# LN2 of an encoder layer: GpSimd multiplies and shifts three of the eight row tiles, ScalarE's queue stores them, and no tile has its bias added by a DMA

## The chip, the cores and the metric

The kernel runs on one core of one Trainium2 chip. The metric is the device time in microseconds (us) of one execution, the median over runs. A core has TensorE (PE, matmuls), VectorE (DVE), ScalarE (ACT), GpSimd (POOL) and SyncE (SP), which here only issues DMAs. Each engine works through its own list of instructions in order; they wait for each other by semaphores. DMAs are issued on SyncE's, ScalarE's or GpSimd's queue and are carried out by 16 DMA engines.

## What is computed

One post-norm encoder layer over 512 tokens of 2048 channels in float32. Two branches (neighbourhood attention and mLSTM) are mixed and projected, added to the input and normalised (LN1); a ConvGLU of width 5504 follows, is added and normalised again (LN2). The change is in the last lines only:

```python
def layer_norm(x, g, b):
    xf = x.astype(jnp.float32)
    mu = jnp.mean(xf, axis=-1, keepdims=True)
    var = jnp.mean(jnp.square(xf - mu), axis=-1, keepdims=True)
    y = (xf - mu) * lax.rsqrt(var + LN_EPS)
    return (y * g + b).astype(x.dtype)
...
        f = conv_glu(x, ffn_w_up[l], ffn_conv_w[l], ffn_conv_b[l], ffn_w_down[l])
        x = layer_norm(DEEPNORM_ALPHA * x + f, ln2_g[l], ln2_b[l])
    return x
```

The vectors ln2_g and ln2_b hold one value per channel (2048), used for every token.

## The kernel before

The float32 products are made of pairs of a high and a low part, and the large matmuls by a scheme of seven products for four quadrants. The last stage, the down projection of the ConvGLU, runs in eight steps (`N_STEPS`) of seven products. Its results are added up in eight tiles `racc[h][n]`, which hold the residual from the start. Tile (h, n) is one half h of the tokens (two groups t of 128, on the 128 partitions) by 512 channels n, so 128 partitions x 1024 float32 = 512 KB. In the lists of instructions they are racc_183 for (0, 0), racc_184 for (0, 1), and so on to racc_190 for (1, 3).

As soon as a tile is complete, VectorE takes its statistics (`stats`, L2301). The last products give the tiles (1, 3), (0, 3) and, behind the very last matmul, (1, 2) (`c21_down`, L2296). Then LN2 ends the kernel:

- `half_norm(h)` on VectorE (L2348 to L2354) makes mean and variance, ScalarE takes the square root (L1473), VectorE the reciprocal and minus the mean times it (`nmu`).
- ScalarE scales and centres the tiles of the half with two activations each (L1478), in the order n = 0 to 3, and raises `hn_rows` once per tile.
- `y_rows(h, n)` on VectorE multiplies the tile by `g2b` (L2360) and adds `b2b` (L2365). Both vectors lie in SBUF on all partitions, 128x2048, loaded by two DMAs on GpSimd's queue (L917) while the last products run. The multiply of (0, 0) stands between the two calls of `half_norm`, the other tiles behind the second.
- For the tiles (0, 0) and (0, 1) (`BIAS_DMAS = 2`) VectorE only multiplies. GpSimd's queue then issues a DMA that adds ln2_b from memory onto the tile (L920), and when it has landed ScalarE's queue stores the tile (L1483). The other six tiles are stored by SyncE's queue as VectorE finishes them (L658). SyncE waits for all eight stores.

The order is written out by hand; no scheduler has a part in it.

Of the kernel before, what the change touches and what calls it, by code (L numbers as in the profile page):

```python
# [22 lines left out]
ALU = mybir.AluOpType  # L23
AX = mybir.AxisListType

P = 128
# [16 lines left out]
ML_H = 4  # L43
# [53 lines left out]
W_GROUPS = 2  # L97
# [6 lines left out]
NGROUP = 4  # L104
# [4 lines left out]
T_W = 8 * W_STEPS  # L109
T_UP = T_W + 3 * FB  # L110
N_LEFT = 6
BIAS_DMAS = 2
N_STEPS = 2 * NGROUP
PIECES = ((0, 2), (2, 2), (4, 1))
REGION_AT = (168, 178, 144, 154, 188)
# [57 lines left out]
def build(nc, x, w_in, na_rpb, ml_conv_w, ml_conv_b, ml_igate_b, ml_fgate_b, ml_norm_w, w_bna, w_bml,  # L173
          w_out, ln1_g, ln1_b, w_up, ffn_conv_w, ffn_conv_b, w_down, ln2_g, ln2_b, consts, out):
    ctx = ExitStack()
    with ctx:
# [3 lines left out]
        def sb(name, shape, offset, dt=F32):  # L180
            return nc.alloc_sbuf_tensor_at(name, shape, dt, offset=ARENA + int(offset))

        def sem(name):
            return ctx.enter_context(nc.semaphore(name))
# [101 lines left out]
        racc = [[sb(f"racc{h}{n}", [P, 2, 512], at * K) for n, at in enumerate(row)] for h, row in enumerate(RES_AT)]  # L286
        g2b = sb("g2b", [P, D], 64 * K)
        b2b = sb("b2b", [P, D], 80 * K)
# [132 lines left out]
        def out_rows(h, n):  # L421
            return out[0, 2 * h * P:(2 * h + 2) * P, n * 512:(n + 1) * 512].rearrange("(t p) c -> p t c", p=P)
# [8 lines left out]
        def strips(ap):  # L431
# [11 lines left out]
        a_op_in = [sem(f"a_op_in{n}") for n in range(7)]  # L443
# [13 lines left out]
        s = {n: sem(n) for n in names}  # L457
# [6 lines left out]
                  "g_formed": ("wg_lo_done", 2), "g_hi": ("gate_rows", 2), "g_lo": ("cols_ps", 1), "g_used": ("par_done", 1),  # L464
                  "g_seed": ("wg_hi_done", 2), "g_p5": ("em_row", 1), "g_u2": ("exp_fx", 1), "g_u3": ("log_fx", 1),
                  "g_low": ("neg_fx", 1), "g_c22": ("rows_a", 1), "g_c12": ("cols_done", 1), "g_na_sum": ("par_ps", 1),
                  "g_ml_sum": ("pool_set", 5), "y_gated": ("std_done", ML_H), "g_na_sg": ("rmask_done", 4), "g_ml_sg": ("var_done", 4)}
        s.update({n: s[first] for n, (first, _) in LATER.items()})
        FROM = {n: count for n, (_, count) in LATER.items()}


# [22 lines left out]
        def _(sp):  # L494
# [157 lines left out]
            for step in range(N_STEPS):  # L652
                down_quadrants(step)

            for k in range(BIAS_DMAS, 8):
                h, n = k // 4, k % 4
                sp.wait_ge(s["y_rows"], k + 1)
                sp.dma_start(out_rows(h, n), racc[h][n][:, :, :]).then_inc(s["out_done"], 16)  # L658
            sp.wait_ge(s["out_done"], 16 * 8)
# [3 lines left out]
        def _(pool):  # L663
# [160 lines left out]
            for i, o in enumerate(OPS):  # L824
# [5 lines left out]
                           accum_op=ALU.add).then_inc(t1_in[0], 16)  # L830
            n, q12 = N_W + 1, quad[0][1][:, :, :]
# [6 lines left out]
            for c in range(4):  # L838
                pool.wait_ge(s["hn_cols_a"], c + 1)
                pool.wait_ge(s["hn_cols_v"], c + 1)  # L840
                for a in range(2):
                    cs = slice(a * 1024 + c * LN_COLS, a * 1024 + (c + 1) * LN_COLS)
# [72 lines left out]
            for i, (tile, src) in enumerate(((g2b, ln2_g), (b2b, ln2_b))):  # L915
                pool.wait_ge(s["op_used"], piece(N_STEPS - 1, i, 2) + 1)
                pool.dma_start(tile[:, :], bass.AP(src.tensor, 0, [[0, P], [1, D]])).then_inc(s["gb_bc"], 16)  # L917
            for n in range(BIAS_DMAS):
                pool.wait_ge(s["y_rows"], n + 1)
                pool.dma_start(racc[0][n][:, :, :], bass.AP(ln2_b.tensor, n * 512, [[0, P], [0, 2], [1, 512]]),  # L920
                               accum_op=ALU.add).then_inc(a_op_in[n], 16)


        @block.scalar
        def _(act):
# [8 lines left out]
            for n, (kb, blocks) in enumerate(X_PIECES):  # L934
                cs = slice(kb * P, (kb + blocks) * P)
# [246 lines left out]
            for step in range(GS):  # L1182
                for i in range(7):
                    n = 7 * step + i
# [286 lines left out]
            for h in range(2):  # L1471
# [3 lines left out]
                for n in range(4):  # L1475
# [2 lines left out]
                        e = nc.scalar.activation(racc[h][n][:, t, :], racc[h][n][:, t, :], ACT.Identity, scale=rstd[:, tt:tt + 1],  # L1478
                                                 bias=nmu[:, tt:tt + 1])
                    e.then_inc(s["hn_rows"], 1)  # L1480
            for n in range(BIAS_DMAS):
                act.wait_ge(a_op_in[n], 16 * (W_GROUPS + NGROUP + 1))
                act.dma_start(out_rows(0, n), racc[0][n][:, :, :]).then_inc(s["out_done"], 16)  # L1483


        @block.vector
        def _(dve):
# [369 lines left out]
            for step in range(GS):  # L1857
                for i in range(7):
                    n = 7 * step + i
# [27 lines left out]
            link = Chain(dve, s["link_mg"])  # L1887
# [24 lines left out]
            for n, (m, _, _) in enumerate(BRANCH):  # L1912
                lo(U_MG, n + HL)
                if n % 8 == 3 and n > 8:
                    pair_lo(n // 8 - 1)
                if n == LAST_UNIT[m] and m < KB - 1:
                    mix(m)
                    if m % 2:
                        pair_sums(m // 2)
# [38 lines left out]
            link = Chain(dve, s["link_wo"])  # L1958
# [386 lines left out]
            def half_norm(h):  # L2345

                for t in range(2 * h, 2 * h + 2):
                    ins = nc.vector.bn_aggr(mv[:, t, :], st[:, t, :, :].rearrange("p a b -> p (a b)"))  # L2348
                link(ins)
                ts = slice(2 * h, 2 * h + 2)  # L2350
                nc.vector.tensor_scalar(veps[:, ts], mv[:, ts, 1], EPS, None, ALU.add).then_inc(s["ln_var"], 1)
                dve.wait_ge(s["ln_std"], 1 + h + 1)
                link(nc.vector.reciprocal(rstd[:, ts], rstd[:, ts]))
                nc.vector.scalar_tensor_tensor(nmu[:, ts], mv[:, ts, 0], -1.0, rstd[:, ts], ALU.mult, ALU.mult).then_inc(s["ln_hn"], 1)  # L2354

            def y_rows(h, n):
                cs = slice(n * 512, (n + 1) * 512)
                r = racc[h][n][:, :, :]
                dve.wait_ge(s["hn_rows"], 4 * h + n + 1)
                scaled = nc.vector.tensor_tensor(r, r, g2b[:, cs].unsqueeze(1).to_broadcast([P, 2, 512]), ALU.mult)  # L2360
                if h == 0 and n < BIAS_DMAS:
                    scaled.then_inc(s["y_rows"], 1)
                    return
                link(scaled)
                nc.vector.tensor_tensor(r, r, b2b[:, cs].unsqueeze(1).to_broadcast([P, 2, 512]), ALU.add).then_inc(s["y_rows"], 1)  # L2365

            half_norm(0)
# [1 line left out]
            stats(1, 2, s["c21_done"], N_C + N_STEPS)  # L2369
            dve.wait_ge(s["gb_bc"], 32)  # L2370
            y_rows(0, 0)
            half_norm(1)
            for h, n in ((0, 1), (0, 2), (0, 3), (1, 0), (1, 1), (1, 2), (1, 3)):
                y_rows(h, n)


# [1 line left out]
        def _(pe):  # L2378
# [46 lines left out]
            def x_columns(n):  # L2425
                for kb in range(2 * n, 2 * n + 2):
                    for piece, (first, _) in enumerate(X_PIECES):
                        if kb == first:
                            pe.wait_ge(x_in[piece], 16)
                    if kb >= 4:  # L2430
                        pe.wait_ge(s["xt_lo_done"], kb - 3)
                    for t in range(TT):
                        last = transpose(ps[:, 4 + kb % 4, t * P:(t + 1) * P], x_tok[:, t, kb * P:(kb + 1) * P])
                    last.then_inc(s["xt_ps"], 1)
# [446 lines left out]
```

## Time and profile before

| | us |
|---|---|
| median of 3 runs | 2704.15 (2702.92 to 2704.60) |
| span of the profiled execution, first to last instruction | 2704.2 |
| TensorE busy | 2660.1 (98%) |
| VectorE busy | 2123.9 (79%) |
| ScalarE busy | 1405.4 (52%) |
| GpSimd busy | 282.7 (10%), nearly all of it the issue of DMAs |
| last matmul ends | about 2679.8 |
| last instruction of VectorE ends | 2701.09 |

The execution's own time is this span: the profile shows nothing around it, and it differs from the median by 0.05 us. In the rows below a line such as "2685.43 0.16 DVE L2354 ..." reads: start and duration in us, engine, line of the kernel, operation, tile written <- tiles read, shapes, and in square brackets how long the engine had been idle and who released it. "DMA to landing" is the time from the issue of a transfer to its arrival.

### The profile page before, as it was taken

The numbers are of one execution on the slowest core, as the hardware profiler recorded it, in microseconds if no ns is written. First come the engines' busy times: TensorE is split into PE (matmuls) and PEld (weight loads), VectorE is DVE, ScalarE is ACT, GpSimd is POOL, SyncE is SP. The second block draws the span as 40 slices with busy tenths as digits, with TensorE's granted clock in tenths as the row PEclk, the third lists the DMA queues.
The fourth block names the chain that finished last, engine by engine and source line by source line (L and its number), as shares of the span: only waits on it lengthen the run. The fifth ranks groups of instructions, "written<-read, shape, count | busy, mean of one in ns | idle before, by whom it ended". The sixth has DMA issues, their size and how long they took to land.

```text
span 2704.2 us, 37067 instructions
## 1 busy us (share of the span) xinstructions
PE 2660.1 (98%) x13940; PEld 2266.2 (84%) x13940; DVE 2123.9 (79%) x2723; ACT 1405.4 (52%) x1897; POOL 282.7 (10%) x355
## 2 busy tenths in 40 slices
PE   9999999999999999999989999999999999999996
PEld 7888888888888888888878888888888888888885
DVE  5655656676777777558898999999999997888888
ACT  4544444444555555334466666666666664444444
POOL 2000011110000000011011111111111001000000
PEclk9999999999999999999999999999999999999998
DMA  5333333334776766788636777777777678357453
GB/s 167 90 90 98 95 97 91 99 93 101 195 168 156 170 150 180 229 286 317 228 96 142 196 202 183 213 198 191 197 212 195 170 193 356 130 203 264 159 191 109
DMA packets 516709, 466.33 MB, mean 172 GB/s; under 512 B 15944, under 2 KB 456572, under 8 KB 511808
## 3 DMA queue, kind: packets, MB, share of 16 engines
q1 hardware_dynamic: 417760, 311.53, 37.3%
q0 software_dynamic: 95600, 147.35, 22.3%
q10 hardware_dynamic: 3184, 5.24, 0.5%
q8 instruction: 104, 1.70, 0.2%
q14 instruction: 61, 0.50, 0.1%
HBM read 385.40 MB, written 78.69 MB: 172 GB/s over the span
## 4 chain that ended last, share of the span: by engine, by line
PE 93%; DVE 6%; ACT 1%; DMA 0%; issue 0%; ACTq 0%; DVEq 0%; SPq 0%
PE ps L2739 20%; PE ps L2741 11%; PE ps L2388 9%; PE ps L2626 9%; PE ps L2390 9%; PE ps L2389 9%; PE ps L2679 6%; PE ps L2681 6%; PE ps L2680 6%; PE ps L2627 5%; PE ps L2382 1%; DVE aop L2104 1%; PE ps L2606 1%; PE ps L2586 0%; DVE dw L1956 0%
## 5 line engine op out<-in xcount | busy, mean ns | idle before, releaser
L2739 PE MATMUL ps<-aop,uw 128*128 128x512 f32 x2408 | 604.4, 392 | 2.4 <-DVE aop L2104 1.6
L2739 PEld LDWEIGHTS ps<-aop,uw 128*128 128x128 f32 x2408 | 432.7, 189 | 81.0 <-DVE aop L2104 3.2
L1956 DVE TENSOR_TENSOR uw<-quad,uw 128x1024 fp32r<-128x1024 f32 x300 | 366.4, 1221 | 52.6 <-ACT uw L1278 51.0
L1492 DVE TENSOR_TENSOR wlo<-raw,whi 128x512 fp32r<-128x512 f32 x256 | 175.1, 688 | 274.9 <-ACT whi L932 270.9
L932 ACT ACTIVATE whi<-raw 128x512 fp32r<-128x512 f32 x256 | 159.6, 629 | 408.5 <-PE ps L2390 403.0
L1278 ACT ACTIVATE uw<-quad 128x1024 fp32r<-128x1024 f32 x301 | 318.0, 1056 | 85.0 <-PE ps L2741 74.9
L2741 PEld LDWEIGHTS ps<-aop,uw 128*128 128x128 f32 x2408 | 329.3, 190 | 24.0
L2741 PE MATMUL ps<-aop,uw 128*128 128x256 f32 x2408 | 336.7, 282 | 0.0
L2388 PE MATMUL ps<-x_hl,whi 128*128 128x512 f32 x768 | 305.7, 398 | 1.1 <-DVE wlo L1492 1.1
L2389 PE MATMUL ps<-x_hl,whi 128*128 128x512 f32 x768 | 300.6, 391 | 0.0
L2390 PE MATMUL ps<-x_hl,wlo 128*128 128x512 f32 x768 | 300.4, 391 | 0.0
L1278 ACT ACTIVATE dw<-region 128x1024 fp32r<-128x1024 f32 x168 | 154.3, 919 | 214.0 <-PE ps L2681 200.8
L1783 DVE TENSOR_TENSOR gw<-gq,gw 128x1024 fp32r<-128x1024 f32 x137 | 167.6, 1224 | 84.0 <-ACT gw L1119 75.5
L1956 DVE TENSOR_TENSOR dw<-region,dw 128x1024 fp32r<-128x1024 f32 x168 | 173.2, 1043 | 66.8 <-ACT dw L1278 66.8
L2679 PE MATMUL ps<-dw,aopb 128*128 128x512 f32 x560 | 218.2, 390 | 1.0 <-DVE dw L1956 1.0
L2681 PE MATMUL ps<-dw,aopb 128*128 128x512 f32 x560 | 217.9, 389 | 0.0
L2680 PE MATMUL ps<-dw,aopb 128*128 128x512 f32 x560 | 217.9, 389 | 0.0
L2388 PEld LDWEIGHTS ps<-x_hl,whi 128*128 128x128 f32 x768 | 145.0, 189 | 32.8 <-DVE wlo L1492 2.2
L2390 PEld LDWEIGHTS ps<-x_hl,wlo 128*128 128x128 f32 x768 | 145.0, 189 | 31.2
L2389 PEld LDWEIGHTS ps<-x_hl,whi 128*128 128x128 f32 x768 | 145.2, 189 | 28.5 <-issue 0.2
L1119 ACT ACTIVATE gw<-gq 128x1024 fp32r<-128x1024 f32 x137 | 144.5, 1056 | 45.0 <-PE ps L2627 42.4
L2626 PE MATMUL ps<-x_sum,gw 128*128 128x512 f32 x640 | 160.6, 393 | 1.0 <-ACT ps L1139 0.8
(342 smaller groups left out, 4604.4 us busy)
## 6 DMA issues: line engine op xcount, KB each, us to landing
quad<-in_ffn_w_up SPq DMA_DIRECT2D x172, 512.0 KB, 3.8
raw<-in_w_in SPq DMA_DIRECT2D x192, 256.0 KB, 2.8
region<-in_ffn_w_down SPq DMA_DIRECT2D x32, 1280.0 KB, 9.6
gq<-in_w_in SPq DMA_DIRECT2D x79, 512.0 KB, 3.8
a_dram<-ah SPq DMA_DIRECT2D x20, 1792.0 KB, 9.2
aopb<-a_dram POOLq DMA_DIRECT2D x28, 1280.0 KB, 7.7
quad<-in_ffn_w_up POOLq DMA_DIRECT2D x43, 512.0 KB, 6.7
w_region<-in_w_out SPq DMA_DIRECT2D x16, 1024.0 KB, 8.6
```

The costliest lines, as they stand in the source:

```text
L1278: nc.scalar.activation(dst, src, ACT.Copy).then_inc(s["op_hi"], 1)
L1492: nc.vector.tensor_tensor(wlo[:, k % HL, :], raw[:, k % RAW, :], whi[:, k % HL, :].bitcast(F32), ALU.subtract).then_inc(w_lo_ready, 1)
L1956: nc.vector.tensor_tensor(w[:, 1, :, :], src, w[:, 0, :, :].bitcast(F32), ALU.subtract).then_inc(s["op_lo"], 1)
L2388: mm(o, a_hi, b_hi, start=first, stop=False)
L2389: mm(o, a_hi, b_lo, start=False, stop=False)
L2390: return mm(o, a_lo, b_hi, start=False, stop=last)
L2626: return mm(bank_halves(bank), gw(n)[:, 0, k, :], a, start=i < 2 and k == 0, stop=False, skip_group_check=True)
L2679: mm(o, a_hi, b_hi, start=first, stop=False, skip_group_check=True)
L2680: mm(o, a_hi, b_lo, start=False, stop=False, skip_group_check=True)
L2681: return mm(o, a_lo, b_hi, start=False, stop=last, skip_group_check=True)
L2739: return mm(ps[:, bank, :], uw[:, n % 3, 0, k, :], a.rearrange("p h t -> p (h t)"), start=i < 2 and k == 0, stop=False, skip_group_check=True)
L2741: return mm(ps[:, bank, 0:256], uw[:, n % 3, 1, k, :], a[:, 0, :], start=False, stop=k == 7, skip_group_check=True)
```

## The change

Three tiles, `Y_POOL`, get both the multiply and the add on GpSimd, and ScalarE's queue stores them. The other five, `Y_VECTOR`, get both on VectorE, and SyncE's queue stores them. The two accumulating DMAs are gone. GpSimd's add waits for its own multiply by `y_half`, and ScalarE's stores wait for `y_pool`; both names are given to semaphores that an earlier stage has used, hence the counts that they start from.

```diff
-BIAS_DMAS = 2
+Y_VECTOR = ((0, 0), (0, 2), (1, 0), (1, 2), (1, 3))
+Y_POOL = ((0, 1), (0, 3), (1, 1))
...
-            for k in range(BIAS_DMAS, 8):
-                h, n = k // 4, k % 4
+            for k, (h, n) in enumerate(Y_VECTOR):
                 sp.wait_ge(s["y_rows"], k + 1)
                 sp.dma_start(out_rows(h, n), racc[h][n][:, :, :]).then_inc(s["out_done"], 16)
...
-            for n in range(BIAS_DMAS):
-                pool.wait_ge(s["y_rows"], n + 1)
-                pool.dma_start(racc[0][n][:, :, :], bass.AP(ln2_b.tensor, n * 512, [[0, P], [0, 2], [1, 512]]),
-                               accum_op=ALU.add).then_inc(a_op_in[n], 16)
+            pool.wait_ge(s["gb_bc"], 32)
+            for k, (h, n) in enumerate(Y_POOL):
+                cs = slice(n * 512, (n + 1) * 512)
+                r = racc[h][n][:, :, :]
+                pool.wait_ge(s["hn_rows"], 4 * h + n + 1)
+                nc.gpsimd.tensor_tensor(r, r, g2b[:, cs].unsqueeze(1).to_broadcast([P, 2, 512]), ALU.mult).then_inc(s["y_half"], 1)
+                pool.wait_ge(s["y_half"], FROM["y_half"] + k + 1)
+                nc.gpsimd.tensor_tensor(r, r, b2b[:, cs].unsqueeze(1).to_broadcast([P, 2, 512]), ALU.add).then_inc(s["y_pool"], 1)
...
-            for n in range(BIAS_DMAS):
-                act.wait_ge(a_op_in[n], 16 * (W_GROUPS + NGROUP + 1))
-                act.dma_start(out_rows(0, n), racc[0][n][:, :, :]).then_inc(s["out_done"], 16)
+            for k, (h, n) in enumerate(Y_POOL):
+                act.wait_ge(s["y_pool"], FROM["y_pool"] + k + 1)
+                act.dma_start(out_rows(h, n), racc[h][n][:, :, :]).then_inc(s["out_done"], 16)
...
-                scaled = nc.vector.tensor_tensor(r, r, g2b[:, cs].unsqueeze(1).to_broadcast([P, 2, 512]), ALU.mult)
-                if h == 0 and n < BIAS_DMAS:
-                    scaled.then_inc(s["y_rows"], 1)
-                    return
-                link(scaled)
+                link(nc.vector.tensor_tensor(r, r, g2b[:, cs].unsqueeze(1).to_broadcast([P, 2, 512]), ALU.mult))
                 nc.vector.tensor_tensor(r, r, b2b[:, cs].unsqueeze(1).to_broadcast([P, 2, 512]), ALU.add).then_inc(s["y_rows"], 1)
...
-            for h, n in ((0, 1), (0, 2), (0, 3), (1, 0), (1, 1), (1, 2), (1, 3)):
+            for h, n in Y_VECTOR[1:]:
                 y_rows(h, n)
```

VectorE's list from the first multiply on, before (L2360 multiplies, L2365 adds, L2348 to L2354 are the second `half_norm`):

```order
2308 L2360 TENSOR_TENSOR racc_183<-racc_183,g2b 128x1024
2309 L2348 BN_AGGR mv<-st 128x2 x2
2310 L2351 TENSOR_SCALAR veps<-mv 128x2
2311 L2353 RECIPROCAL rstd<-rstd 128x2
2312 L2354 SCALAR_TENSOR_TENSOR nmu<-mv,rstd 128x2
2313 L2360 TENSOR_TENSOR racc_184<-racc_184,g2b 128x1024
2314 L2360 TENSOR_TENSOR racc_185<-racc_185,g2b 128x1024
2315 L2365 TENSOR_TENSOR racc_185<-racc_185,b2b 128x1024
2316 L2360 TENSOR_TENSOR racc_186<-racc_186,g2b 128x1024
2317 L2365 TENSOR_TENSOR racc_186<-racc_186,b2b 128x1024
```

and the same place after the change, where multiplies have become L2364 and adds L2365:

```order
2308 L2364 TENSOR_TENSOR racc_183<-racc_183,g2b 128x1024
2309 L2365 TENSOR_TENSOR racc_183<-racc_183,b2b 128x1024
2310 L2352 BN_AGGR mv<-st 128x2 x2
2311 L2355 TENSOR_SCALAR veps<-mv 128x2
2312 L2357 RECIPROCAL rstd<-rstd 128x2
2313 L2358 SCALAR_TENSOR_TENSOR nmu<-mv,rstd 128x2
2314 L2364 TENSOR_TENSOR racc_185<-racc_185,g2b 128x1024
2315 L2365 TENSOR_TENSOR racc_185<-racc_185,b2b 128x1024
2316 L2364 TENSOR_TENSOR racc_187<-racc_187,g2b 128x1024
2317 L2365 TENSOR_TENSOR racc_187<-racc_187,b2b 128x1024
```

The add of (0, 0) has moved ahead of the second `half_norm`, and the tiles (0, 1) and (0, 3), racc_184 and racc_186, are gone from the list; further down (1, 1), racc_188, is too.

The end of GpSimd's list, as the difference of the two:

```order
 L917 DMA g2b<-in_ln_g 128x2048
 L917 DMA b2b<-in_ln_b 128x2048
-L920 DMA racc_183<-in_ln_b 128x2x512
-L920 DMA racc_184<-in_ln_b 128x2x512
-L176 UNCONDITIONAL_BRANCH
+L923 TENSOR_TENSOR racc_184<-racc_184,g2b 128x1024
+L925 TENSOR_TENSOR racc_184<-racc_184,b2b 128x1024
+L923 TENSOR_TENSOR racc_186<-racc_186,g2b 128x1024
+L925 TENSOR_TENSOR racc_186<-racc_186,b2b 128x1024
+L923 TENSOR_TENSOR racc_188<-racc_188,g2b 128x1024
+L925 TENSOR_TENSOR racc_188<-racc_188,b2b 128x1024
```

Two DMA issues have made way for six instructions that read and write SBUF.

## Rows read from the trace of the kernel before

**Rows 1.** The page, busy tenths of TensorE in 40 equal slices.

```profile
PE   9999999999999999999989999999999999999996
```

**Rows 2.** Chain of waits from 2684: start us, us, engine, tile, line.

```profile
2685.43 0.16 DVE nmu L2354
2685.59 2.28 DVE racc L2360 x2
2687.89 1.22 DVE racc L2365
2689.11 1.15 DVE racc L2360
2690.26 0.02 issue
2690.28 1.22 DVE racc L2365
...
2699.86 1.23 DVE racc L2365
```

**Rows 3.** Timeline of VectorE, 2678 to 2686.

```profile
2678.52 0.17 DVE L2351 TENSOR_SCALAR veps<-mv 128x2 f32<-128x2 f32 x1
...
2679.16 0.16 DVE L2354 SCALAR_TENSOR_TENSOR nmu<-mv,rstd 128x2 f32<-128x2 f32 x1
...
2682.36 1.23 DVE L2360 TENSOR_TENSOR racc<-racc,g2b 128x1024 f32<-128x1024 f32 x1
...
2683.91 0.17 DVE L2351 TENSOR_SCALAR veps<-mv 128x2 f32<-128x2 f32 x1
2685.23 0.17 DVE L2353 RECIPROCAL rstd<-rstd 128x2 f32<-128x2 f32 x1 [1.14 <-ACT rstd L1473]
```

**Rows 4.** Groups by line, VectorE, 2678 to 2704: busy us, mean ns.

```profile
L2360 DVE TENSOR_TENSOR racc<-racc,g2b 128x1024 f32<-128x1024 f32 x8 | 9.7, 1218 | 0.0
L2365 DVE TENSOR_TENSOR racc<-racc,b2b 128x1024 f32<-128x1024 f32 x6 | 7.3, 1224 | 0.2
```

**Rows 5.** Timeline of ScalarE, 2679 to 2692.

```profile
2679.35 5.75 ACT L1478 ACTIVATE racc<-racc,nmu,rstd 128x512 f32<-128x512 f32 x8 [0.43 <-DVE nmu L2354]
2685.01 0.19 ACT L1473 ACTIVATE rstd<-veps 128x2 f32<-128x2 f32 x1
2685.62 5.04 ACT L1478 ACTIVATE racc<-racc,nmu,rstd 128x512 f32<-128x512 f32 x7 [0.43 <-DVE nmu L2354]
```

**Rows 6.** Timeline of GpSimd and VectorE, 1385 to 1393.

```profile
1385.87 1.22 DVE L1956 TENSOR_TENSOR uw<-quad,uw 128x1024 fp32r<-128x1024 f32 x1
1387.01 1.28 DVE L2030 BATCH_NORM_STATS2 st<-res 128x6 f32<-128x512 f32 x2
1387.26 2.40 POOL L835 TENSOR_TENSOR uw<-quad,uw 128x1024 fp32r<-128x1024 f32 x1 [31.94 <-DVE uw L1956]
...
1388.32 1.22 DVE L2025 TENSOR_TENSOR res<-res,ps 128x1024 f32<-128x1024 f32 x1
1389.57 1.29 DVE L2030 BATCH_NORM_STATS2 st<-res 128x6 f32<-128x512 f32 x2
1389.63 2.39 POOL L837 TENSOR_TENSOR quad<-quad,quad 128x1024 f32<-128x1024 f32 x1
...
1391.56 0.49 DVE L2080 TENSOR_SCALAR veps<-mv 128x4 f32<-128x4 f32 x1
```

**Rows 7.** Single lines: duration ns min/median/max, first and last start us.

```profile
L1729 DVE TENSOR_SCALAR smax<-smax x16: 169/170/171, 411.4 to 683.0; 128x4 f32<-128x4 f32 x16
...
L835 POOLq MODIFY_POOL_CONFIG  x2: 705/705/705, 1354.6 to 1354.7; - x2
```

**Rows 8.** Load of b2b: timeline of GpSimd, and issues (median us to landing).

```profile
2644.68 0.55 POOL L917 DMA_DIRECT2D b2b<-in_ln_b  x1 [6.30 <-PE ps L2681]
...
b2b<-in_ln_b POOLq DMA_DIRECT2D x1, 1024.0 KB, 4.8
```

**Rows 9.** Stores of SyncE's queue, L658: issue time ns, then landing.

```profile
L658 SPq DMA_DIRECT2D out<-racc x6: 372/372/384, 2689.1 to 2701.1; - x6
...
DMA to landing us min/median/max: 2.7/5.2/6.0
```

**Rows 10.** Windows: busy us of each engine, PEclk, DMA share, GB/s.

```profile
2694.00:2696.00 2.00, 0.00 (x0) 0.00 (x0) 1.97 (x2) 0.00 (x0) 0.00 (x0) 0.50 1.05 409
```

More of the change, by code:

```diff
@@ L466, in build @@
                   "g_low": ("neg_fx", 1), "g_c22": ("rows_a", 1), "g_c12": ("cols_done", 1), "g_na_sum": ("par_ps", 1),
-                  "g_ml_sum": ("pool_set", 5), "y_gated": ("std_done", ML_H), "g_na_sg": ("rmask_done", 4), "g_ml_sg": ("var_done", 4)}
+                  "g_ml_sum": ("pool_set", 5), "y_gated": ("std_done", ML_H), "y_pool": ("e_done", 4 * ML_H), "y_half": ("smx_done", 16), "g_na_sg": ("rmask_done", 4), "g_ml_sg": ("var_done", 4)}
         s.update({n: s[first] for n, (first, _) in LATER.items()})
```

## The prediction, on record before the changed kernel ran

> **What bounds the kernel now.** I read the page first: TensorE is busy in all 40 slices, so nearly all of the 2704.2 us is matmul work which this change does not touch [rows 1]. Only what runs after the last matmul can answer to it, so I went on to the chain of waits over the last 20 us, then to the timelines of VectorE, ScalarE and GpSimd there. The reader is to see in the chain that from 2685.59 on it lies wholly on VectorE: L2360 (multiply) and L2365 (add), one behind the other without a gap, to 2699.86 + 1.23 = 2701.09 [rows 2]. VectorE does eight multiplies of 1.22 us and six adds of 1.22 us there [rows 4]; a tile with both costs 2.39 us (2687.89 to 2690.28, add to add) [rows 2]. Behind the last add come the last store, 2.7 us from issue to landing [rows 9], and the end of the program: 2704.2 - 2701.09 = 3.1 us. ScalarE is not late: its eight activations of the first half run 2679.35 to 2685.10, 0.71 us apart, and those of the second from 2685.62 [rows 5]. The DMA engines are full at 409 GB/s at 2694 to 2696 [rows 10], but the store of a 0.52 MB tile needs 1.28 us at that rate, and VectorE delivers one per 2.39 us. The backlog comes from the two bias transfers and the stores held behind them.
>
> **The change, part by part.** The profiled execution's span, 2704.2 us, and the median of the runs, 2704.15, agree, so I add to the span and nothing for what lies around it. Everything up to 2682.36, the start of the first multiply [rows 3], is instruction for instruction as before.
>
> Removed from VectorE: the multiplies of (0, 1), (0, 3) and (1, 1) and the adds of the last two; added: the add of (0, 0), which a DMA did. Fourteen instructions become ten, five tiles of 2.39. The add of (0, 0) now stands ahead of the second half_norm: its L2351 moves from 2683.91 to 2685.16 [rows 3]. Before, this pass waited for ScalarE until 2685.23 anyway [rows 3]. From L2351 to the next activation are 0.83 us in the first half (2678.52 to 2679.35) [rows 3, 5], so the second half's activations start at 2685.99, not 2685.62: 0.37 us later, and with them L2360 of tile (0, 2), at 2685.9. Four more tiles of 2.39 end at 2695.5, against 2701.09. ScalarE keeps ahead: (1, 3) is ready at 2685.99 + 8 x 0.71 = 2691.7, wanted at 2693.1.
>
> Added to GpSimd: six tensor_tensor of 128x1024. The two that the trace has took 2.40 and 2.39 us [rows 6]. Tile (0, 1) is ready at 2679.35 + 4 x 0.71 + the tail of one activation = 2682.3; GpSimd started 0.17 us behind the end of the VectorE instruction that released it (1387.09 to 1387.26) [rows 6], so 2682.45. Each add waits for its own multiply, three times 0.17 at most. Alone the chain is 6 x 2.40 + 0.5 = 14.9 us and ends at 2697.35. The last store, now on ScalarE's queue and behind no activation any more, adds the same 3.1 us: 2700.5.
>
> Costs I put at nothing. The wait for the vectors g2b and b2b: b2b is issued at 2644.68 and lands 4.8 us later [rows 8], 33 us early. The code load of GpSimd: its MODIFY_POOL_CONFIG, 2 x 0.71 us, ran at 1354.6, long before the instruction that it stood for at 1387.26 [rows 7]; should there be one more, GpSimd is idle from 2645.2 to 2682 and hides it. If it stood behind the wait it would cost 1.4. The Trainium skill, "GPSIMD Engine Reference", section 2.1, has some 6 us for the first call to freshly loaded code; no row here shows that time by itself, and the same 37 us would hide it. The stores: the SP queue gets five, in the order of VectorE's tiles; ScalarE's three stand behind all its activations, as the two did, and hold nothing up. Eight tiles at 1.28 us are 10.2 us of transfer, begun some 4 us earlier than now; the two accumulating transfers on GpSimd's queue, the only other traffic, are gone.
>
> What remains is the unknown: whether VectorE and GpSimd can do this side by side. Here VectorE's instructions read two tensors in SBUF each (the tile and g2b or b2b), and so do GpSimd's. In 2704 us GpSimd has two such instructions. Beside them VectorE ran BATCH_NORM_STATS2, with one SBUF input, at its usual 1.29 us for two, and L2025, whose second input is in PSUM, at its usual 1.22 [rows 6]. But L2080, a TENSOR_SCALAR from SBUF to SBUF of 128x4, took 491 ns, and ended at 1392.05, when GpSimd's L837 (1389.63 + 2.39 = 1392.02) had ended [rows 6]; sixteen of the same size elsewhere took 169 to 171 ns [rows 7]. So there is something that the two engines share, it isn't shared by halves (the small instruction stood to the end of the big one), and VectorE needs it in some forms and not in others. A form with two SBUF tensors never met a GpSimd tensor_tensor. Bounds: nothing (2700.5), or every one of VectorE's ten excludes every one of GpSimd's six.
>
> In the serial case the work adds up. From 2682.36: 5 x 2.39 = 12.0 on VectorE, 6 x 2.40 = 14.4 on GpSimd, 0.3 for the small L2351 and L2354, which have to find a gap too: 26.7, to 2709.1, and 3.1 behind it: **2712.2 us**. Who goes first changes which engine ends last, not the sum. ScalarE's second half is then late (L2351 waits for GpSimd as L2080 did), but GpSimd has its second tile meanwhile. To this, 12 handovers of up to 0.17 give at most +2.0; a VectorE instruction that is already set up when it is let through may save some 0.15 (L2080 ended 0.03 behind L837, where it takes 0.17), ten times 0.15: -1.5. So 2710.7 to 2714.2 by itself.
>
> I take the serial end. The nearest row in operation, L2025, speaks for the other; but it differs in just the thing that would need a second way into SBUF, and the one row where the engines met over something shared shows a full stop. The Trainium skill, "SBUF — State Buffer", section "Who interferes with whom", states that a VectorE instruction with two SBUF inputs contends with a GpSimd instruction that reads SBUF, and that the later one waits to the other's end. The trace agrees on the manner, by L2080; that a tensor_tensor is caught no run here shows. By that rule the sum is 2712.2, without it 2700.5 to 2700.8.
>
> **The rivals.** (A) Side by side, the other sign: two-tensor instructions do not exclude each other. Only L2351 is held, as the row of L2080 shows: it comes at 2685.16 in the middle of GpSimd's second instruction, which ends at 2687.4. From the end of L2351 to the next VectorE tile are 0.65 us (2678.69 to 2679.34, by L2354's end) [rows 3], so tile (0, 2) starts at 2688.1, four tiles end at 2697.7, and the kernel at 2700.8; GpSimd's chain gives 2700.5. That is 3.4 us faster. For it: L2025 and the statistics, not slowed [rows 6]. Against: they read one SBUF tensor. It decides if the multiplies at L2364 keep 1.22 us while GpSimd works.
>
> (B) Partial: the two get through in turns of less than an instruction, or only one of GpSimd's two input streams is caught. VectorE and GpSimd then overlap for about half of the 11.7 us that separate A from the serial case: about 2706.5, slower by 2.4. For it: nothing in the rows but that a two-tensor form is unseen; against: L2080's full stop.
>
> (C) GpSimd's chain is the bound and has costs that I don't see (a start-up of each wait above 0.17, slower instructions with a broadcast input): each 0.1 us on an instruction is 0.6 at the end, in A 2701 to 2703. It is in A's range.
>
> That the change doesn't do what it says I exclude: the order of instructions has the six on GpSimd and the ten on VectorE.
>
> **How the numbers follow.** Serial 0.60, A with C 0.25, B 0.15. The time is that of the likeliest, 2712.2, own range 2710.7 to 2714.2. The range over the cases must take in A, as 0.25 is more than 2 in 10: 2700.3 to 2714.2. A measurement of this kernel tells 0.2% (5.4 us) from no change. Below 2698.7 only a gain that no case has: 0.03. From 2698.7 to 2709.6: A and nearly all of B, 0.36. Above: the serial case and a rest of B, 0.61.
>
> **What would show it.** In the timeline of the last 25 us: instructions at L2364 and L2365 longer than 1.22 us while GpSimd's L923 and L925 run, or these longer than 2.40, with ends that coincide with the other engine's ends; the sum of both engines' undisturbed times near the whole stretch; ScalarE's second half starting near 2690 and not near 2686. The prediction is wrong if the long durations are absent: then VectorE ends near 2697.7 and I mistook a form for a rule. It is wrong in another way if the last GpSimd add ends more than 3 us behind VectorE, with the last store alone on ScalarE's queue.

## The result and the profile after

The changed kernel takes 2710.59 us (median of 11 runs, 2708.77 to 2712.07), the kernel before 2704.49 (11 runs, 2702.92 to 2705.61). The ratio is 1.0022, 95% interval [1.0014, 1.0031]: slower by 6.1 us (3.8 to 8.4). The profiled execution took 2708.77 us, with a span of 2707.2. That is not what I had assumed of the kernel before, where I wrote that nothing lies around the span: in all 193 executions for which both are on record, 83 of them of the kernel before, the time is 1.5 to 1.6 us longer than the span. That the span 2704.2 and the median 2704.15 agreed was chance.

To compare two traces I take the end stretch T, from the start of the first gamma multiply on VectorE to the end of the span. Everything in front of it is the same list of instructions (from e6 on with a few copies on ScalarE more), but it doesn't take the same time in each execution: over the twelve profiles of this study that multiply starts between 2679.03 and 2682.68. T leaves this scatter out, and no cost of a change hides in front of it: from the end of the last matmul, as the profile has it, to the first multiply are 2.61 to 2.67 us in all twelve. Before, T was 2704.2 - 2682.36 = 21.84 us [rows 3]. After, it is 2707.2 - 2679.27 = 27.93. The difference is 6.1 us, as in the medians. How exact that is, their interval leaves open.

VectorE's timeline after (start us, duration, line, operation; L2364 multiplies, L2365 adds, L2355 and L2358 are the small instructions of `half_norm`) answers to rows 3 and 4:

```profile
2679.27 1.22 DVE L2364 TENSOR_TENSOR racc<-racc,g2b 128x1024 f32<-128x1024 f32 x1
2680.53 3.25 DVE L2365 TENSOR_TENSOR racc<-racc,b2b 128x1024 f32<-128x1024 f32 x1
...
2684.11 1.90 DVE L2355 TENSOR_SCALAR veps<-mv 128x2 f32<-128x2 f32 x1
...
2686.47 1.82 DVE L2358 SCALAR_TENSOR_TENSOR nmu<-mv,rstd 128x2 f32<-128x2 f32 x1
2688.22 1.21 DVE L2364 TENSOR_TENSOR racc<-racc,g2b 128x1024 f32<-128x1024 f32 x1
2689.46 3.26 DVE L2365 TENSOR_TENSOR racc<-racc,b2b 128x1024 f32<-128x1024 f32 x1
2692.64 3.36 DVE L2364 TENSOR_TENSOR racc<-racc,g2b 128x1024 f32<-128x1024 f32 x1
2696.04 3.25 DVE L2365 TENSOR_TENSOR racc<-racc,b2b 128x1024 f32<-128x1024 f32 x1
2699.21 1.21 DVE L2364 TENSOR_TENSOR racc<-racc,g2b 128x1024 f32<-128x1024 f32 x1
...
2702.84 1.22 DVE L2365 TENSOR_TENSOR racc<-racc,b2b 128x1024 f32<-128x1024 f32 x1
```

GpSimd's timeline over the same stretch:

```profile
2679.37 3.33 POOL L923 TENSOR_TENSOR racc<-racc,g2b 128x1024 f32<-128x1024 f32 x1 [37.20 <-ACT racc L1482]
2682.78 3.19 POOL L925 TENSOR_TENSOR racc<-racc,b2b 128x1024 f32<-128x1024 f32 x1
2685.94 2.34 POOL L923 TENSOR_TENSOR racc<-racc,g2b 128x1024 f32<-128x1024 f32 x1
2688.36 3.28 POOL L925 TENSOR_TENSOR racc<-racc,b2b 128x1024 f32<-128x1024 f32 x1
2691.59 3.33 POOL L923 TENSOR_TENSOR racc<-racc,g2b 128x1024 f32<-128x1024 f32 x1
2695.00 3.20 POOL L925 TENSOR_TENSOR racc<-racc,b2b 128x1024 f32<-128x1024 f32 x1
```

Read the two together, by the ends. VectorE's multiply ends at 2680.49; GpSimd's first instruction, begun at 2679.37, ends 2.21 us later, at 2682.70; VectorE's add, begun at 2680.53, ends 1.08 us after that, at 2683.78; GpSimd's second ends 2.19 later again. They take turns. Even the 128x2 instructions wait: L2358 ends at 2688.29 with GpSimd's third at 2688.28. From 2699.2 on GpSimd is done, and VectorE is back at 1.22. VectorE's six long instructions are 2.03, 1.73, 1.66, 2.04, 2.14 and 2.03 us over their undisturbed times, 11.6 together, one for each of GpSimd's six. Undisturbed, VectorE's new list makes T = 3.53 + 4 x 2.39 + 3.1 = 16.2 us (3.53 is the first tile with the second `half_norm` in e1 below, from 2679.03 to 2682.56); with 11.6 it is 27.8.

The chain of waits confirms what is late: it is VectorE again.

```profile
2680.53 3.25 DVE racc L2365
...
2684.11 1.91 DVE veps L2355
...
2686.47 1.82 DVE nmu L2358
```

### The profile page after: what moved, and what is told of

It is laid out like the page before. It is cut to its first block, busy times and chain, and to the rows that moved or that the text cites. A ratio compares the mean times of both kernels' runs of the same rounds, so it can differ in the third digit from the quotient of the medians.

```text
span 2707.2 us, 37068 instructions
## 1 busy us (share of the span) xinstructions
PE 2656.4 (98%) x13940; PEld 2263.6 (84%) x13940; DVE 2131.1 (79%) x2719; ACT 1405.8 (52%) x1897; POOL 299.8 (11%) x359
## 4 chain that ended last, share of the span: by engine, by line
PE 93%; DVE 6%; ACT 1%; DMA 0%; issue 0%; ACTq 0%; DVEq 0%; SPq 0%
PE ps L2739 20%; PE ps L2741 11%; PE ps L2388 9%; PE ps L2626 9%; PE ps L2390 9%; PE ps L2389 9%; PE ps L2679 6%; PE ps L2681 6%; PE ps L2680 6%; PE ps L2627 5%; PE ps L2382 1%; DVE aop L2108 1%; PE ps L2606 1%; DVE racc L2365 0%; PE ps L2586 0%
```

## The experiments

All are edits of the changed kernel. Times are medians beside the kernel before on the same chip, where it took 2704.50 us beside e1, e2, e4 and e6, 2704.56 beside e3, e5, e7 and e8 (31 runs each) and 2704.19 beside e9 and e10 (21 runs). In the medians hardly a difference of 2 us can be read. Each T comes from a single profile, so that 0.3 us can be read in it is an estimate. What supports it: for each of the eleven kernels, T and the median differ from those of the kernel before by the same amount to within 0.5 us.

| kernel | T, us | median, us | ratio to before, interval |
|---|---|---|---|
| before | 21.8 | 2704.5 | |
| changed: three tiles on GpSimd | 27.9 | 2710.59 | 1.0022 [1.0014, 1.0031] |
| e1: none | 23.5 | 2706.45 | 1.0008 [0.9998, 1.0018] |
| e2: one | 24.9 | 2707.41 | 1.0012 [1.0002, 1.0022] |
| e3: two | 26.1 | 2708.68 | 1.0016 [1.0006, 1.0025] |
| e4: GpSimd only writes | 18.3 | 2701.02 | 0.9989 [0.9979, 0.9998] |
| e5: GpSimd reads one tensor | 22.9 | 2705.6 | 1.0005 [0.9995, 1.0014] |
| e6: VectorE's second input in PSUM | 19.3 | 2702.03 | 0.9993 [0.9983, 1.0002] |
| e7: and the statistics too | 18.3 | 2701.12 | 0.9989 [0.9979, 0.9999] |
| e8: and GpSimd starts a tile earlier | 17.4 | 2699.94 | 0.9983 [0.9974, 0.9993] |
| e9: e5 and e6 together | 20.6 | 2703.43 | 0.9997 [0.9987, 1.0007] |
| e10: e8, two copies later | 17.3 | 2700.11 | 0.9985 [0.9976, 0.9994] |

**How many tiles (e1, e2, e3).**

```diff
-Y_VECTOR = ((0, 0), (0, 2), (1, 0), (1, 2), (1, 3))
-Y_POOL = ((0, 1), (0, 3), (1, 1))
+Y_POOL = ()                     # e1, all eight in Y_VECTOR
+Y_POOL = ((0, 1),)              # e2
+Y_POOL = ((0, 1), (0, 3))       # e3
```

> All eight tiles on VectorE (16 multiplies and adds), GpSimd does nothing, no bias DMA. I give the end stretch T, from the start of the first multiply to the end of the span: 21.8 us in the kernel before, 27.9 in the changed one. Both theories (exclusion between the engines, or GpSimd instructions that are just slow for another reason) expect no instruction over 1.23 us and T = 3.5 + 7 x 2.39 + 3.1 = 23.4, so 1.5 us over the kernel before. If moving the add of the first tile ahead of the second half_norm, or dropping the DMAs, were itself a cost, T would be well over 24.

> GpSimd has only tile (0, 1), VectorE the other seven. Exclusion: GpSimd's two instructions of about 2.2 us each take their time out of VectorE's, which loses two instructions of its own: T between 24 and 25.4, slower than all eight on VectorE by about 1 to 2. Engines side by side: T = 21.0, 0.8 faster than the kernel before.

> GpSimd has tiles (0, 1) and (0, 3), VectorE six. The end stretch T (first multiply to end of span) was 23.5 us with no tile on GpSimd, 24.9 with one, 27.9 with three. Exclusion: each tile gives VectorE back 2.39 and takes 2 x 2.2 less what falls into VectorE's waiting, so T between the two neighbours, 26 to 27, and no tile is worth moving. Rival, a fixed cost of having GpSimd in at all: T would fall back towards 24.

T is 23.5 with none, then 24.9, 26.1, 27.9: each tile moved to GpSimd costs 1.2 to 1.9 us instead of giving back the 2.39 that VectorE no longer spends on it. e1 came out at its sum, and e2 and e3 lie within the ranges that exclusion gave. e1 also clears the rest of the change: with GpSimd idle no instruction of VectorE was over 1.23 us, and the price of two tiles' adds on VectorE in place of the bias DMAs is the 1.6 us of that sum: two adds, 2.5 us, less the shorter wait for ScalarE's square root (0.27 us, where it was 1.14 [rows 3]).

**What GpSimd has to do to be in the way (e4, e5, e9).**

```diff
-                nc.gpsimd.tensor_tensor(r, r, g2b[:, cs]..., ALU.mult).then_inc(s["y_half"], 1)
+                pool.wait_ge(s["y_pool"], FROM["y_pool"] + k)                              # e4
+                spare = region[REGIONS[N_STEPS - 1][0]][:, 0:5, :]
+                nc.gpsimd.memset(spare, 0.0).then_inc(s["y_half"], 1)                      # e4
+                nc.gpsimd.tensor_scalar(r, r, 1.0, None, ALU.mult).then_inc(s["y_half"], 1)   # e5, e9
...
```

The adds are replaced in the same way.

> As the changed kernel, but GpSimd's six instructions are memsets of 128x2560 on a spare tile, which write SBUF and read nothing (gamma and beta are left off the three tiles). They should take some 2.3 us each. Exclusion on the way by which VectorE reads its second tensor: multiplies and adds stay at 1.22, T about 18 to 20, and only the small TENSOR_SCALAR may be held. If instead any GpSimd instruction on SBUF slows VectorE: instructions of 3.2 us as in the changed kernel, T about 28.

GpSimd's six memsets took 2.23 us each, about as long as its tensor_tensor. VectorE's timeline beside them:

```profile
2679.30 1.22 DVE L2366 TENSOR_TENSOR racc<-racc,g2b 128x1024 f32<-128x1024 f32 x1
2680.55 1.22 DVE L2367 TENSOR_TENSOR racc<-racc,b2b 128x1024 f32<-128x1024 f32 x1
...
2682.11 1.79 DVE L2357 TENSOR_SCALAR veps<-mv 128x2 f32<-128x2 f32 x1
...
2684.37 0.16 DVE L2360 SCALAR_TENSOR_TENSOR nmu<-mv,rstd 128x2 f32<-128x2 f32 x1
```

and GpSimd's second memset there:

```profile
2681.65 2.23 POOL L927 MEMSET region<- 128x2560 f32 x1
```

The instructions with two SBUF inputs are free, large and small. The TENSOR_SCALAR is not: it ends at 2683.90, with the memset (2683.88). So there are two kinds of conflict: an instruction with two inputs in SBUF is held only beside a GpSimd instruction that reads, a TENSOR_SCALAR from SBUF to SBUF also beside one that only writes. Size and one input alone don't decide: RECIPROCAL (128x2) and BATCH_NORM_AGGREGATE (128x24 to 128x2), also from SBUF to SBUF, kept 0.17 and 0.37 us in the changed kernel in the middle of GpSimd's instructions (2686.28 and 2683.71).

> As the changed kernel, but GpSimd's six are tensor_scalar in place (times 1, plus 0): one tensor read instead of two, and g2b and b2b are read by VectorE alone (gamma and beta are left off the three tiles). Exclusion whenever GpSimd reads SBUF at all: VectorE's multiplies and adds are still held to the end of GpSimd's instructions, so over 1.22 us, and T = 12 to 13 plus six times GpSimd's undisturbed time plus 3. Rival, that the two meet over the vectors g2b and b2b, or only where GpSimd has two inputs: VectorE at 1.22 throughout.

VectorE was held, so one read is enough, and the vectors g2b and b2b have no part in it. But it was not held to the end of GpSimd's instructions, as the expectation had it. Its multiplies took 2.06 us where they met them, 0.84 too long, while GpSimd's own instructions took 2.77 to 3.73 us. One pair, VectorE's line and GpSimd's:

```profile
2689.76 2.06 DVE L2364 TENSOR_TENSOR racc<-racc,g2b 128x1024 f32<-128x1024 f32 x1
```

```profile
2689.15 3.33 POOL L923 TENSOR_SCALAR racc<-racc 128x1024 f32<-128x1024 f32 x1
```

The multiply ends at 2691.82, GpSimd's instruction at 2692.48. With its sum for whole instructions the expectation would have had T at 12.5 + 6 x 2.77 + 3 = 32; it was 22.9, and GpSimd's chain, not VectorE's, sets it. e9 was made for this.

> The one-read instructions of e5 on GpSimd together with VectorE's second input from PSUM as in e6 (gamma and beta are left off the three tiles). It gives the undisturbed time of GpSimd's tensor_scalar. In e5 VectorE was held for only 0.7 to 0.85 us behind instructions of 2.8 to 3.7 us. If the way is given back when GpSimd has read its input, and not at the end of its instruction, the undisturbed time is well above 1 us, some 2.3 to 2.8, all six are equal, and VectorE is at 1.22 throughout. If VectorE was held to GpSimd's end in e5 after all, the undisturbed time would be 1 us or less.

With VectorE's second input in PSUM all ten are at 1.21 or 1.22, and GpSimd's tensor_scalar shows its undisturbed time:

```profile
2682.41 2.79 POOL L923 TENSOR_SCALAR racc<-racc 128x1024 f32<-128x1024 f32 x1 [37.73 <-ACT racc L1490]
2685.29 2.77 POOL L925 TENSOR_SCALAR racc<-racc 128x1024 f32<-128x1024 f32 x1
```

Two small instructions are still held: L2363 is the TENSOR_SCALAR from SBUF to SBUF, L2366 reads two tensors in SBUF:

```profile
2684.58 0.65 DVE L2363 TENSOR_SCALAR veps<-mv 128x2 f32<-128x2 f32 x1
...
2685.70 0.64 DVE L2366 SCALAR_TENSOR_TENSOR nmu<-mv,rstd 128x2 f32<-128x2 f32 x1
```

L2363 ends at 2685.23, when GpSimd's first instruction has ended (2685.20). L2366 ends at 2686.34, only 1.05 us into GpSimd's second, which goes on to 2688.06. So a two-input instruction is let in long before GpSimd's tensor_scalar ends; the end of the instruction, as a rival, is out. That it is let in when GpSimd has read its input is my reading: no row shows the reading by itself. It fits the memsets, which read nothing and hold nothing of this kind, and it would mean that in GpSimd's tensor_tensor the reading lasts nearly to the end (2.2 us of 2.35), which is why the changed kernel looks like a full stop.

**The other side: VectorE reads SBUF once (e6, e7).** ScalarE copies six pieces of 512 channels of g2b and b2b into PSUM banks that the matmuls no longer use.

```diff
+            for tile, n, bank in ((g2b, 0, 6), (b2b, 0, 7), (g2b, 2, 0), (b2b, 2, 1)):
+                nc.scalar.activation(ps[:, bank, :], tile[:, n * 512:(n + 1) * 512], ACT.Copy).then_inc(s["gb_ps"], 1)
...
-                link(nc.vector.tensor_tensor(r, r, g2b[:, cs]..., ALU.mult))
+                link(nc.vector.tensor_tensor(r, r, ps[:, bank, :].unsqueeze(1).to_broadcast([P, 2, 512]), ALU.mult))
...
+                m = ps[:, 2, 0:4].rearrange("p (t c) -> p t c", c=2) if h else mv[:, 0:2, :]     # e7
```

> As the changed kernel, but ScalarE has copied the pieces of g2b and b2b that VectorE needs to free PSUM banks, so VectorE's multiplies and adds read one tensor in SBUF and one in PSUM. GpSimd works as before. Exclusion by the second SBUF input: all of VectorE's ten at 1.22 us, GpSimd's six at 2.4, only the small instructions of half_norm held for 1 to 2 us; T = 18.4 to 20.8, 1 to 3.4 us faster than the kernel before. Rival, a mutual slowing by any SBUF traffic of the two engines or by both working on SBUF tiles: still 3.2 us, T about 27 to 28.

Nothing else has changed for GpSimd, and the long instructions are gone. VectorE:

```profile
2682.60 1.22 DVE L2374 TENSOR_TENSOR racc<-racc,ps 128x1024 f32<-128x1024 f32 x1
...
2684.90 1.80 DVE L2366 SCALAR_TENSOR_TENSOR nmu<-mv,rstd 128x2 f32<-128x2 f32 x1
2686.62 1.21 DVE L2373 TENSOR_TENSOR racc<-racc,ps 128x1024 f32<-128x1024 f32 x1
2687.86 1.22 DVE L2374 TENSOR_TENSOR racc<-racc,ps 128x1024 f32<-128x1024 f32 x1
```

GpSimd:

```profile
2681.90 2.36 POOL L923 TENSOR_TENSOR racc<-racc,g2b 128x1024 f32<-128x1024 f32 x1 [37.70 <-ACT racc L1490]
2684.34 2.33 POOL L925 TENSOR_TENSOR racc<-racc,b2b 128x1024 f32<-128x1024 f32 x1
2686.64 2.36 POOL L923 TENSOR_TENSOR racc<-racc,g2b 128x1024 f32<-128x1024 f32 x1
```

The one instruction of VectorE that still reads two SBUF tensors, of two elements each per partition, waits to 2686.70 for GpSimd's add (2686.67), and ScalarE's second half with it. The TENSOR_SCALAR, L2363, fell between GpSimd's first two instructions (2684.15 to 2684.32) and took 0.17 us.

> e6 with mean and variance of the second half written to PSUM, so the small scalar_tensor_tensor that took 1.80 us there has one SBUF input, and with the last two copies of ScalarE moved behind tile (1, 1). Exclusion by the second SBUF input, whatever the size of the instruction: it is back at 0.16, nothing on VectorE is held any more, VectorE's last add ends 1.7 us earlier, GpSimd's last add then ends last: T about 17.8 to 18.3, against 19.3 in e6. Rival, the small instruction waits for something else: stays at 1.8.

L2367, which is this instruction in e7, took 0.16 us in the middle of GpSimd's add (2683.90 to 2686.25), and so did the TENSOR_SCALAR, which now reads PSUM:

```profile
2684.19 0.16 DVE L2364 TENSOR_SCALAR veps<-ps 128x2 f32<-128x2 f32 x1
...
2684.82 0.16 DVE L2367 SCALAR_TENSOR_TENSOR nmu<-ps,rstd 128x2 f32<-128x2 f32 x1
```

VectorE's last add ended 1.0 us earlier after the first multiply, not 1.7: the two moved copies made it wait 0.66 us for ScalarE. T fell by 0.9, to 18.3; GpSimd's last add, which ends at 2695.75, is now the last instruction.

**A version that beats both kernels (e8, e10).** GpSimd takes (0, 0) in place of (0, 1) and (1, 0) in place of (1, 1), and ScalarE does (1, 1) ahead of (1, 0); the lines below show only the tiles.

```diff
-Y_VECTOR = ((0, 0), (0, 2), (1, 0), (1, 2), (1, 3))
-Y_POOL = ((0, 1), (0, 3), (1, 1))
+Y_VECTOR = ((0, 1), (0, 2), (1, 1), (1, 2), (1, 3))
+Y_POOL = ((0, 0), (0, 3), (1, 0))
```

> e7 with GpSimd's tiles (0, 0), (0, 3), (1, 0), so that it starts 1.4 us earlier, and VectorE's (0, 1), (0, 2), (1, 1), (1, 2), (1, 3). Both engines should end within 1 us of each other: T 16.2 to 17.2, 4.5 to 5.5 us faster than the kernel before (0.17 to 0.2%). If something is still shared, GpSimd's six are over 2.4 us or VectorE's over 1.22, and T stays at 18 or more.

> e8 with ScalarE's last two copies to PSUM behind tile (1, 2) instead of behind (1, 0), where VectorE waited 0.66 us for the tile (1, 2). That wait goes, VectorE's last add ends 0.66 us earlier, on GpSimd nothing changes: T 16.7 against 17.4, 5 us faster than the kernel before. If GpSimd's store is last instead, T stays above 17.

e8 is 4.6 us faster than the kernel before by the medians, ratio 0.9983 [0.9974, 0.9993], 4.4 by T; T, at 17.4, is just above the range expected for it. e10 did what it should on VectorE, whose wait of 0.66 us is gone, and gave 0.1 us in T. The expectation of 16.7 failed; T stayed above 17, as its other case had it. GpSimd's last add ends at 2695.63 and VectorE's at 2695.83; from there 4.2 us are left to the end of the span, not 3.1. The windows of e10 from 2697 (the second last column is the share of the DMA engines, the last GB/s) show why:

```profile
2697.00:2698.00 1.00, 0.00 (x0) 0.00 (x0) 0.00 (x0) 0.00 (x0) 0.00 (x0) 0.50 1.04 406
2698.00:2699.00 1.00, 0.00 (x0) 0.00 (x0) 0.00 (x0) 0.00 (x0) 0.00 (x0) 0.50 1.06 412
```

Two stores of 0.52 MB come at once and share the 16 DMA engines, so 1.1 us of transfer are no longer hidden. The other kernels agree. The closer the last instructions of the two engines end, the more is left behind the later one: 4.36 us at 0.05 us apart (e6), 4.17 at 0.20 (e10), 3.95 at 0.46 (e7), 3.48 at 0.97 (e4 and e8), and 3.1 where one engine ends alone (changed kernel, e1, e2, e3, e5, e9). Between e8 and e10 the medians tell nothing (2699.94 and 2700.11).

## Why the prediction was right, and where it was off

- **The place.** What stands behind the last matmul sets the difference: 6.1 us by the medians, 6.1 by T. Right.
- **The exclusion, taken at 0.60.** Right, and shown from both sides: by e6 and e7, where VectorE's second input was in PSUM, and by e4, where GpSimd did not read. The row that carried the choice, L2080 [rows 6], was the right one for the manner, but e4 shows that it is the other kind of conflict: a TENSOR_SCALAR is held beside a GpSimd instruction that only writes, too. That a tensor_tensor is held did not follow from it. It was a guess by resemblance, with the Trainium skill, "SBUF — State Buffer", section "Who interferes with whom", on its side. That section's rule on who contends holds here (e6 against the changed kernel). That the later one waits to the other's end does not hold for the form with two inputs: in e9 such an instruction ended 1.05 us into a GpSimd instruction of 2.77. The measurement decides.
- **The size of the serial sum.** From the first multiply to VectorE's last add I had 26.7 us; it was 24.79. Laid end to end, each from the end of the other engine's, VectorE's ten long instructions took 11.5 us of it, where I had 12.0, GpSimd's six 13.3, where I had 14.4, and the small ones nothing of their own, where I had 0.3. The main term at fault is the whole 2.40 us for each GpSimd instruction: it ended 2.2 us after VectorE's (once 2.31). A large VectorE instruction that was held ended 1.08 us after GpSimd's, not 1.22. I had a saving on VectorE's side, up to 1.5 us, as possible and did not take it into the forecast; the one on GpSimd's side I did not see.
- **The absolute time.** 2712.2 was forecast, 2710.59 measured, 0.1 below the range that I gave the serial case by itself (2710.7 to 2714.2); the stated range holds it because it reaches down to side by side. Three errors stand in the forecast. The sum is 1.9 us too long. The end stretch starts at 2682.36, 1.3 later than in a median execution of the changed kernel (2709.0 - 27.93 = 2681.07). And nothing stands for what lies around the span, 1.6 us. So 2712.2 - 1.9 - 1.3 + 1.6 = 2710.6: that the last two nearly cancel is luck, and the absolute time proves no more than T does. As a difference the forecast was 8.05 us, and it was 6.1.
- **The small instructions.** I gave them 0.3 us and had L2351 wait in the second half. Two of the six holds are on them (L2355, L2358), 3.4 us of 11.6. ScalarE's second half started at 2688.33, 9.1 us after the first multiply, where I had it near 2690, 7.6 us after.
- **Rivals.** Side by side (0.25): the six long rows of VectorE in the changed kernel, and the ends that coincide, speak against it. It forecast 2700.8 for a kernel without exclusion; the nearest to that are e6, with one hold left, at 2702.03, and e7, with none, at 2701.12. Partial (0.15): the full waits speak against it. GpSimd's chain as the bound (C): its last add ended 5.9 us before VectorE's, and beside an undisturbed VectorE its instructions with a broadcast input took 2.35 us (e6). Costs put at nothing (the load of the vectors, a code load, the stores): in order, no time is seen for them; the last stores landed 2.7 to 2.9 us after issue.
- **The chances.** "Slower by over 0.2%" at 0.61: the ratio is 1.0022, so only just, and its interval, from 1.0014, doesn't settle it.

## What to carry to other kernels

Before work is moved from VectorE to GpSimd, list for both what each instruction reads: a VectorE instruction with two inputs in SBUF and a GpSimd instruction that reads SBUF take turns, and since GpSimd needs 2.35 us for what VectorE does in 1.22, each tile moved made this kernel slower. A TENSOR_SCALAR from SBUF to SBUF belongs on the list too. With VectorE's second input in PSUM the same split gained: 2.6 us by T in e6, and 3.5 in e7, where the interval of the medians just leaves out no gain (up to 0.9999). And look at the smallest instructions on the chain: one of 128x2 waits as long as one of 128x1024.

## What the runs showed that I had not expected

- GpSimd's tensor_scalar of 128x1024, one input, takes 2.77 us, longer than its tensor_tensor with two, 2.35 (e9, e6). Yet it holds VectorE's two-input instructions for less: they ended 1.05 us into it. Why it takes longer stays open.
- There are two kinds of hold on VectorE: with two SBUF inputs, for a part of GpSimd's instruction that I take for its reading (0.64 us for L2366 in e9, none beside memsets in e4); TENSOR_SCALAR from SBUF to SBUF, until GpSimd's instruction ends, even a memset (1.79 us in e4).
- The end stretch starts anywhere within 3.4 us (2679.03 to 2682.45) in the seven profiles up to e5 whose list in front of it is the same. The mean granted TensorE clock goes with the length: the kernel before had spans of 2700.8 to 2703.0 us in its 25 executions at 0.996 and 2702.2 to 2704.7 in its 58 at 0.995. What in the matmul stages makes this stays open.
- Two last stores that start together cost up to 1.3 us over one alone (e6, 4.36 against 3.1 us to the end of the span).
